# Decoder layer with two mixers: output products with whole weights, no idle products, and the gate product moved to GpSimd

**Profiler page.** The page is one execution under the profiler, slowest core; times in us unless marked ns, Lnnn a source line. Parts: engine busy times, 40 slices in busy tenths (PEclk is TensorE's granted clock), DMA queues, the critical chain, the costliest instruction groups (busy, mean ns, idle before and its releaser), DMA issues.

```text
span 609.5 us, 8795 instructions; the slowest of 8 cores (596.9 to 609.5 us)
## 1 busy us (share of the span) xinstructions
PE 549.2 (90%) x3326; PEld 426.4 (70%) x3326; DVE 408.1 (67%) x700; ACT 324.3 (53%) x522; POOL 260.9 (43%) x213
## 2 busy tenths in 40 slices
PE   3669999999999989979999988999999999997984
PEld 1235778888887867656777757877887878866773
DVE  1796568877798997768999867345455555535333
ACT  3633466674566445656777582624545445464332
POOL 0856342444244559996788817021010011034440
PEclk9779999999999999999999898999999999889999
DMA  8502336643665313221211011031112223024310
GB/s 206 193 0 70 104 109 180 172 127 111 171 177 142 96 45 89 75 103 43 59 44 53 1 41 44 8 119 45 42 45 51 51 95 87 1 69 139 105 34 34
DMA packets 38457, 51.49 MB, mean 84 GB/s; under 512 B 25552, under 2 KB 27024, under 8 KB 38416
## 3 DMA queue, kind: packets, MB, share of 16 engines
q1 hardware_dynamic: 38416, 50.94, 28.9%
HBM read 47.22 MB, written 3.70 MB: 84 GB/s over the span
## 4 chain that ended last, share of the span: by engine, by line
PE 53%; DVE 15%; POOL 13%; issue 7%; ACT 6%; DMA 4%; SPq 1%; ACTq 0%; DVEq 0%; POOLq 0%
PE pp L1544 12%; PE pp L1566 11%; POOL w_lo L624 7%; PE pair L1582 4%; PE pp L1692 3%; PE pair L1910 3%; DVE work L1089 3%; ACT w_hi L722 3%; PE pair L1892 2%; PE pair L1773 2%; PE pair L1646 2%; POOL dg_inv L455 2%; POOL zz L451 2%; PE pair L1917 2%; DMA w_raw<-in_w_q 2%
## 5 line engine op out<-in xcount | busy, mean ns | idle before, releaser
L624 POOL TENSOR_TENSOR w_lo<-w_raw,w_hi 128x1024 fp32r<-128x1024 f32 x28 | 69.0, 2465 | 173.6 <-ACT w_hi L722 173.6
L1544 PE MATMUL pp<-hT_hi,w_hi 128*128 128x512 f32 x256 | 106.3, 415 | 7.8 <-DVE hT_lo L1097 3.7
L1544 PE MATMUL pp<-hT_hi,w_lo 128*128 128x512 f32 x256 | 101.4, 396 | 0.0
L1544 PE MATMUL pp<-hT_lo,w_hi 128*128 128x512 f32 x256 | 101.1, 395 | 0.0
L1544 PEld LDWEIGHTS pp<-hT_hi,w_hi 128*128 128x128 f32 x256 | 48.6, 190 | 27.8 <-issue 7.6
L1310 DVE SCALAR_TENSOR_TENSOR work<-work,eglast,pair 128x128 f32<-128x128 f32 x48 | 16.6, 345 | 73.0 <-PE pair L1917 73.0
L1566 PE MATMUL pp<-hT_hi,w_hi 128*128 128x512 f32 x128 | 55.9, 437 | 3.3 <-DVE work L1153 2.1
L1544 PEld LDWEIGHTS pp<-hT_lo,w_hi 128*128 128x128 f32 x256 | 48.7, 190 | 10.8 <-issue 1.7
L1544 PEld LDWEIGHTS pp<-hT_hi,w_lo 128*128 128x128 f32 x256 | 48.8, 191 | 10.4
L1566 PE MATMUL pp<-hT_hi,w_lo 128*128 128x512 f32 x128 | 55.9, 437 | 0.0
L1566 PE MATMUL pp<-hT_lo,w_hi 128*128 128x512 f32 x128 | 53.5, 418 | 0.0
(11 more groups left out here) (255 smaller groups left out, 1336.6 us busy)
## 6 DMA issues: line engine op xcount, KB each, us to landing
grams<-in_xT SPq DMA_DIRECT2D x8, 512.0 KB, 11.4
w_raw<-in_w_k SPq DMA_DIRECT2D x8, 512.0 KB, 4.2
w_raw<-in_w_z SPq DMA_DIRECT2D x8, 512.0 KB, 5.0
work<-in_w_z SPq DMA_DIRECT2D x8, 512.0 KB, 3.6
work<-gc_rows SPq DMA_DIRECT2D x8, 512.0 KB, 6.4
w_raw<-in_w_x SPq DMA_DIRECT2D x8, 512.0 KB, 3.9
w_raw<-in_w_v SPq DMA_DIRECT2D x8, 512.0 KB, 3.7
w_raw<-in_w_o SPq DMA_DIRECT2D x8, 512.0 KB, 3.8
```

Source lines behind the costliest of these rows:

```text
L624: nc.gpsimd.tensor_tensor(w_lo[buf][:], w_raw[RAWS[unit][0]][:], w_hi[buf][:].bitcast(F32), ALU.subtract).then_inc(lo_split[buf], 1)
L1544: mm = nc.tensor.matmul(dst[:, cols], w[buf][:, d * P:(d + 1) * P], h[:, d, cols], start=(r == 0), stop=(r == PASSES * KT - 1))
```

**Old kernel.**

| | before |
|---|---|
| median of 3 runs | 608.33 us (608.33 to 613.98) |
| profiled execution's own time | 611.3 us |
| its span on the slowest core (core 7) | 609.5 us |
| spans of the 8 cores | 596.9 to 609.5 us |
| TensorE busy | 549.2 us (90%) |
| VectorE, ScalarE, GpSimd busy | 408.1, 324.3, 260.9 us |
| mean granted TensorE clock, core 7 | 0.967 |

**Computes.**

```python
h = rmsnorm(x, norm_w)
proj = h @ w_in                       # x-part, z gates, q, k, v, and the small b and a
xc = causal_dwconv(lru_x) + b
y_lru = gated_rmsnorm(rg_lru(xc), lru_z, w)              # 8 heads of 128
q, k, v = split(silu(causal_dwconv(dn_qkv)))             # q, k L2-normalised
def step(state, xs):                  # gated delta rule, chunk after chunk of one head
    v_new = u_i - w_i @ state
    o_i = (q_i * exp(gc_i)) @ state + attn_i @ v_new
    state = state * exp(g_last) + (k_i * exp(g_last - gc_i)).T @ v_new
y_dn = gated_rmsnorm(o, dn_z, dn_norm_w)                 # 8 heads of 128
y = concatenate([y_lru, y_dn])                           # 2048 wide: 16 units of 128
out = rmsnorm(x + y @ w_out, final_norm_w)
```

**Change tried.** All 16 output units now take whole float32 weights, which the DMA lays straight into buffers as they come free (`O_FREE` counts the heads that must have ended; three go to the weight buffers `w_raw`). The rounding and the subtraction of the output weights (`out_high`, `out_low`), the low part of y (`y_low`) and the idle products are gone. The products of the two chains lie next to each other, with both gaps behind them. The product of a delta head with its gate goes from VectorE to GpSimd, and the scaling with the reciprocal root from VectorE to ScalarE.

```diff
-O_PLAIN = 4
-O_SPLIT = {4: (5, 1), 5: (6, 1), 6: (6, 3), ...
-O_LOAD = [2, 3, 4, 5, 4, 4, 4, 5, 6, 6, 6, 7, 7, 7, 7, 8]
+O_LOAD = [2, 3, 4, 5, 2, 4, 5, 5, 5, 5, 6, 6, 7, 7, 7, 7]
+O_FREE = {0: 1, 1: 2, 2: 3, 3: 4, 7: 2, 8: 3, 9: 4, 10: 5, 11: 5, 12: 6, 13: 6, 14: 6, 15: 6}
+O_RAW = {4: 2, 5: 0, 6: 1}
...
 def load_o(n):
+    if n in O_FREE:
+        sp_eng.wait_ge(attn_done, O_FREE[n])
+    else:
+        before = RAWS["o", n][2]
+        sp_eng.wait_ge(lo_split[before[0]], before[1] + 1)
         sp_eng.wait_ge(h_turned, NH)
+    sp_eng.dma_start(o_whole[n], t["w_o"][o_head(n)]).then_inc(o_whole_in[n], 16)
...
# GpSimd
-                        for n in o_split(s, k):
-                            out_low(n)
+                        if k == 0 and s > 1:
+                            own_gate(s - 2)
+def own_gate(h):
+    pool.wait_ge(o_ready, h + 1)
+    pool.wait_ge(z_gated, 2 + h // 4 + 1)
+    nc.gpsimd.tensor_tensor(zcols(NH + h), o_sum, zcols(NH + h), ALU.mult).then_inc(o_scaled, 1)
...
# ScalarE
-                    for n in o_split(s, k):
-                        out_high(n)
+                    if k == 2 and s > 1:
+                        own_scale(s - 2)
+def own_scale(h):
+    act.wait_ge(o_rec, h + 1)
+    act.wait_ge(o_scaled, h + 1)
+    nc.scalar.activation(zcols(NH + h), zcols(NH + h), ACT.Copy, scale=small[:, 6, h:h + 1]).then_inc(dn_y, 1)
...
# VectorE
-    nc.vector.tensor_tensor(zcols(NH + h), o_sum, zcols(NH + h), ALU.mult).then_inc(o_scaled, 1)
-    nc.vector.tensor_scalar(zcols(NH + h), zcols(NH + h), small[:, 6, h:h + 1], None, ALU.mult)
-                    for n in o_turned_chunk(s, k - 1):
-                        y_low(n)
...
# TensorE, one half of a unit
-                    if n < O_PLAIN:
-                        mm = nc.tensor.matmul(out_ps[:, cols], y_whole(n), o_whole(n)[:, cols], ...)
-                    else:
-                        pe.wait_ge(o_low_done, n - O_PLAIN + 1)
-                        pe.wait_ge(y_lo_done, n - O_PLAIN + 1)
-                        for k, (y, w) in enumerate(((y_hi, o_hi), (y_hi, o_lo), (y_lo, o_hi))):
-                            mm = nc.tensor.matmul(out_ps[:, cols], y[n % 2], w(n)[:, cols], ...)
+                    pe.wait_ge(o_whole_in[n], 16)
+                    pe.wait_ge(y_done, n + 1)
+                    mm = nc.tensor.matmul(out_ps[:, cols], y_whole(n), o_whole[n][:, cols], ...)
...
-                    if (s, gap) >= IDLE_FROM and not o_turned(s, gap) and not o_multiplied(s, gap):
-                        keep_busy(s, gap)
...
                         if s > 0:
                             read(s - 1, HALF_NC + i)
-                        fill(s, 6 * i)
                         if s < NH and i > 0:
                             read(s, i)
+                        fill(s, 6 * i)
                         fill(s, 6 * i + 1)
                         if s > 0:
                             solve(s - 1, HALF_NC + i)
-                        fill(s, 6 * i + 2)
                         if s < NH:
                             solve(s, i)
+                        fill(s, 6 * i + 2)
                         fill(s, 6 * i + 3)
                         if s > 0:
                             carry(s - 1, HALF_NC + i)
-                        fill(s, 6 * i + 4)
                         if s < NH:
                             carry(s, i)
+                        fill(s, 6 * i + 4)
                         fill(s, 6 * i + 5)
```

More of the change, by code:

```diff
@@ L96 @@
 O_STEP = 1
-O_PLAIN = 4
-O_SPLIT = {4: (5, 1), 5: (6, 1), 6: (6, 3), 7: (6, 5), 8: (6, 7), 9: (7, 1), 10: (7, 3), 11: (7, 5), 12: (7, 7),
-           13: (8, 1), 14: (8, 3), 15: (8, 5)}
-O_LOAD = [2, 3, 4, 5, 4, 4, 4, 5, 6, 6, 6, 7, 7, 7, 7, 8]
+O_LOAD = [2, 3, 4, 5, 2, 4, 5, 5, 5, 5, 6, 6, 7, 7, 7, 7]
+O_FREE = {0: 1, 1: 2, 2: 3, 3: 4, 7: 2, 8: 3, 9: 4, 10: 5, 11: 5, 12: 6, 13: 6, 14: 6, 15: 6}
+O_RAW = {4: 2, 5: 0, 6: 1}
 V_SPLIT = 6
-IDLE_FROM = (7, 0)
 def o_head(n):
@@ L124, in o_turned_chunk @@
     return [n for n in range(O_UNITS) if (OUT[n][1], o_chunk(OUT[n][2])) == (slot, k)]
-def o_split(slot, k):
-    return [n for n in range(O_PLAIN, O_UNITS) if O_SPLIT[n] == (slot, k)]
 def o_bank(n):
@@ L168, in weight_places @@
         put(("v", h), h % 2, h % 2)
-    for n in range(O_PLAIN, O_UNITS):
-        raw = (n + 2) % 3
+    for n, raw in O_RAW.items():
         raws["o", n] = (raw, count[raw], last[raw])
-        last[raw] = ("o", n)
-        count[raw] += 1
     return places, raws
@@ L266, in build @@
         wg = [sb(f"wg{i}", [P, 2, P]) for i in range(2)]
-        y_split = sb("y_split", [P, 2, 2, P], F32R)
+        wab_split = sb("wab_split", [P, 2, P], F32R)
         ident, triu = (consts[:, i * P:(i + 1) * P] for i in range(2))
@@ L287, in build @@
         wab = keys[:, NH - 3, 0:KT * 2 * NH]
-        wab_hi, wab_lo = y_split[:, 0, 0, :], y_split[:, 0, 1, :]
-        y_hi, y_lo = ([y_split[:, i, j, :] for i in range(2)] for j in range(2))
+        wab_hi, wab_lo = wab_split[:, 0, :], wab_split[:, 1, :]
         w_raw = w_raw01 + [work[4]]
@@ L306, in build, with gram_space @@
         kd = [b[:].rearrange("p (c d) -> p c d", d=P) for b in (dg_blk, work[1], dg_blk1)]
[L307 to L318, removed]
+        def gram_space(h):
+            return grams[:, h].rearrange("p c i -> p (c i)")
+        o_whole = [keys[:, n, :] for n in range(4)] + [w_raw[O_RAW[n]][:] for n in range(4, 7)] \
+            + [gram_space(h) for h in range(1, 4)] + [keys[:, 4, :], gram_space(4), keys[:, 5, :], gram_space(5)] \
+            + [work[5][:], dg_blk1[:]]
         def y_whole(n):
             return grams[:, 0, n % 2, :]
-        x_own = keys[:, O_PLAIN, :]
+        x_own = work[3][:]
         final_w = dg_inv1[:]
-        out_junk = work[3][:]
+        out_junk = keys[:, 6, :]
         pp = [ps(f"pp{i}", [P, S]) for i in range(2)]
@@ L409, in build @@
             sem(n) for n in "attn_done o1_ready o_ready o_squared o_mean o_root o_rec o_scaled dn_y".split())
-        o_high_done, o_low_done, o_projected = sem("o_high_done"), sem("o_low_done"), sem("o_projected")
-        o_whole_in = [sem(f"o_whole_in{n}") for n in range(O_PLAIN)]
-        y_turned, y_hi_done, y_lo_done = sem("y_turned"), sem("y_hi_done"), sem("y_lo_done")
+        o_projected = sem("o_projected")
+        o_whole_in = [sem(f"o_whole_in{n}") for n in range(O_UNITS)]
+        y_turned, y_done = sem("y_turned"), sem("y_done")
         added, out_squared, out_mean, out_root, out_rec, normed = (
@@ L474, in _ @@
             def _(sp_eng):
[L475 to L479, removed]
-                    else:
-                        sp_eng.wait_ge(lo_split[before[0]], before[1] + 1)
                 def load(unit, src):
                     raw, _, before = RAWS[unit]
-                    raw_free(before)
+                    if before is not None:
+                        sp_eng.wait_ge(lo_split[before[0]], before[1] + 1)
                     if unit == q_unit(0):
@@ L490, in load_o @@
                 def load_o(n):
-                    if n < O_PLAIN:
[L492 to L497, removed]
+                    if n in O_FREE:
+                        sp_eng.wait_ge(attn_done, O_FREE[n])
+                    else:
+                        before = RAWS["o", n][2]
+                        sp_eng.wait_ge(lo_split[before[0]], before[1] + 1)
                         sp_eng.wait_ge(h_turned, NH)
-                    sp_eng.dma_start(w_raw[raw][:], t["w_o"][o_head(n)]).then_inc(w_in[raw], 16)
+                    sp_eng.dma_start(o_whole[n], t["w_o"][o_head(n)]).then_inc(o_whole_in[n], 16)
                 def decay_rows(h):
@@ L611, in _ @@
                     if s == 6:
-                        sp_eng.wait_ge(attn_done, O_PLAIN + 1)
+                        sp_eng.wait_ge(vo_ready, 2 * NH)
                         sp_eng.dma_start(x_own, t["x_own"]).then_inc(own_in, 16)
@@ L712, in _ @@
                             inverse(pool, nc.gpsimd, 1, INV_PRE[2] + k, INV_PRE[2] + k + 1)
+                own_gate(NH - 1)
             @block.scalar
@@ L722, in high @@
                     nc.scalar.activation(w_hi[buf][:], w_raw[raw][:], ACT.Copy).then_inc(hi_split[buf], 1)
[L724 to L733, removed]
                 def square(n):
@@ L908, in level64, with y_copy @@
                                          ACT.Copy, scale=-1.0).then_inc(level_act, 1)
-                def y_high(n):
+                def y_copy(n):
                     e = o_head(n)
@@ L915, in y_high @@
                         act.wait_ge(o_projected, n - 1)
-                    nc.scalar.activation(y_whole(n) if n < O_PLAIN else y_hi[n % 2], y_ps(n), ACT.Copy, scale=par[:, col:col + 1]) \
-                        .then_inc(y_hi_done, 1)
+                    nc.scalar.activation(y_whole(n), y_ps(n), ACT.Copy, scale=par[:, col:col + 1]).then_inc(y_done, 1)
                 def solution(h, k):
@@ L930, in own_read @@
                         .then_inc(o1_ready, 1)
+                def own_scale(h):
```

(32 more changed lines are left out.)

**After the run.** Run time went down by 0.76%.

| | before | after |
|---|---|---|
| median of 21 runs | 610.12 us | 606.21 us |
| ratio after/before, 95% interval | | 0.9924 (0.9905 to 0.9944) |
| slots 2 to 5, each | 25.5 us | 27.35 us |
| slot 6 on an undisturbed core | 23.05 us | 24.2 us |
| slot 7, slot 8 | 23.8, 21.3 us | 16.8, 15.4 us |

The change is faster by 0.8%, some 4.6 us, where 10 us were forecast. The time lies in the forecast range of 590 to 609 us. The ratio compares executions without a die at a lowered clock, so it is not the quotient of the two medians. The slot times are worked out from the trace: the distance from the start of one head's last product (`attn_done`) to that of the next head's. They agree on all eight cores within 0.05 us wherever the granted clock is 1.00.

The account below looks back on a forecast made before the run. In slots 7 and 8 the chain of waits was taken to run through TensorE's in-order products; shortening them to 17 and 15 us gives 13 us, less 2 to 3 held back for VectorE queueing: 598 us, range 590 to 609.

Parts of the forecast that it names:

- Slots 0 to 6 are packed with projections: Slots 0 to 6: packed with projections before and after the change, so their times should not move.
- The gate product on GpSimd and the scaling on ScalarE are not last: The two steps moved to GpSimd and ScalarE: claimed not to be last; no time was set against them.
- Both chains asking VectorE at once: Slots 7 and 8: queueing where both lanes now ask VectorE at once; 2 to 3 us of the gain held back.
- the sum of 13 us: Slots 7 and 8 without idle products: 17 us for 24 and 15 us for 21, together 13 us gained.
- The forecast slots of 17 and 15 us: Slots 7 and 8: chain products, ten output halves each at 0.86 us, turns and waiting make 17 and 15 us.
- priced at 13.8 us less what comes back as waiting: Slots 7 and 8: removing 32 idle products of 0.43 us frees 13.8 us of TensorE, part returning as waiting.
- 3.8 for 24 output halves: Output halves on TensorE: whole float32 takes 0.86 us against 0.70 in three passes; 24 halves add 3.8 us.
- The strongest way to the other side, the clock: Slots 7 and 8: TensorE waits more, clock falls to 1.2 GHz, about 620 us; slower by over 1%: chance 0.10.

**Why the prediction was wrong in size and right in direction.**

**The main cause.** The stretch the change is about gained what was forecast, and the stretches said not to move gave most of it back. (A slot is the stretch from the last product of one head to that of the next.) Slots 7 and 8 together went from 45.1 to 32.3 us, 12.8 less (forecast: 13). Slots 2 to 5 went from 25.5 to 27.35 us each, 7.4 more; slot 6 took 1.2 more on cores at full clock, and the stretch from the first chunk to the end of slot 1 went from 42.4 to 44.9 us on cores at full clock, 2.5 more. That leaves 1.7 us between undisturbed cores, and the fastest cores of the two profiles do differ by 1.4 us (596.9 and 595.5). Of the 11.1 us given back, the scaling of the delta heads on ScalarE took 5.9 (1.17 us in each of slots 2 to 5 and the 1.2 of slot 6), and the placing of the two chains' products next to each other (side by side), with both gaps behind them, 5.2 (0.68 us in each of slots 2 to 5 and the 2.5 ahead of them). This split holds when the scaling is undone first; in slots 2 to 5 undoing the order alone brought nothing. With the scaling of the delta heads put back on VectorE and the TensorE order of before, and everything else of the change kept, the kernel took 598.84 us, 0.9797 of the kernel before, and slots 2 to 5 were back at 25.50 us. The forecast had nothing for these 11.1 us. That the time still fell into the range of 590 to 609 us comes from the width of the range.

**Slots 0 to 6 are packed with projections and should not move: this step failed.** That TensorE is full there was taken to mean that nothing else matters there. TensorE was busy 24.5 of 25.5 us in a slot, but it runs in program order, and some of its products wait for a step of ScalarE or VectorE. The larger part, and the one that shows in the time of the slowest core, is the scaling by the reciprocal root, moved from VectorE to ScalarE: put back alone, it brought slots 2 to 5 from 27.35 to 26.18 us and the kernel to 599.53 us (0.9816). Ahead of it, in the changed kernel, ScalarE stood still 2.44 us for VectorE's reciprocal, with the copies that TensorE needs queued behind. With the same scaling on ScalarE two steps later the slots took 26.18 us as well, so it is the wait and its place, not the 0.4 us of work. The Trainium skill says in PSUM — Partial Sum Buffer, Engine vs sequencer instructions, that the queues of ScalarE, VectorE and GpSimd are strict first in, first out; the trace agrees: the copy into `zz`, which a TensorE product waits for and which did not depend on the scaling, started at 485.21 us, 0.02 us after the scaling ended.

**The gate product on GpSimd and the scaling on ScalarE are not last, so they cost nothing: half right.** The first is true in slots 2 to 5 (0.46 us on GpSimd, slots unmoved at 25.50 us with it). The second is true in slots 7 and 8, whose times are the same with the scaling on either engine (16.84 and 15.43 us), and false in slots 2 to 6.

**Both chains asking VectorE at once, 2 to 3 us held back for slots 7 and 8: a cost there is, but not there.** With the scaling on VectorE the side-by-side order costs 0.68 us in each of slots 2 to 5 (26.18 against 25.50 us), where it takes three projection products away from ahead of the second chain's read; and it saves 0.52 us in slot 7 (16.84 against 17.36). The stretch from the first chunk to the end of slot 1 took 44.9 to 50.5 us in the profiles with the chains side by side, and 42.4 to 44.5 in those with them apart; which wait makes up these 2.5 us was not traced. The two losses don't add: with the scaling on ScalarE slots 3 to 5 took 27.35 us side by side and 27.38 apart, because the path from a convolution tap on VectorE over the reciprocal, the scaling and the copy sets the time in both orders.

**Slots 7 and 8, the sum of 13 us: right at 12.8, over terms that were not all of the right size.** The forecast slots of 17 and 15 us were 16.8 and 15.4. The idle products (32 products whose result nothing uses) were priced at 13.8 us less what comes back as waiting. Beside whole weights, with the scaling and the order of before, putting them back took the two slots from 32.79 to 40.64 us, 7.85 more. Of the 6 us between, the trace without them shows 3.1 as idle time of TensorE; the rest is not accounted for.

Whole weights, no subtractions and the gate product on GpSimd together gave 4.5 us (45.1 to 40.64), and the side-by-side order the last 0.5. With the first three, and the idle products still in, TensorE's busy time in the two slots rose by 1.7 us (38.9 to 40.6), where the forecast added 3.8 for 24 output halves of 512 columns, of which 20 lie in these slots; its idle time fell from 6.2 us to none. Of the 6.2 us, 3.2 (1.77 in slot 7 and 1.44 in slot 8) came behind a VectorE step that stood still beside GpSimd's subtraction. Slot 8 before, core 3:

```profile
569.86 2.36 POOL L629 TENSOR_TENSOR hT_hi<-work,hT_hi 128x1024 fp32r<-128x1024 f32 x1 [4.29 <-ACT hT_hi L733]
...
569.98 2.39 DVE L1320 TENSOR_TENSOR zs<-work,zs 128x128 f32<-128x128 f32 x1
...
572.68 0.49 PE L1910 MATMUL pair<-work,grams 128*128 128x128 f32 x2 [1.44 <-DVE work L1299]
...
576.77 1.90 DVE L1333 TENSOR_SCALAR zs<-zs,small 128x128 f32<-128x128 f32 x1
```

The gate product (L1320) took 2.39 us there and 0.29 where no subtraction ran; the scaling (L1333), beside the next subtraction, took 1.90, and 0.29 in slots 2 to 4. The Trainium skill, SBUF — State Buffer, Who interferes with whom, says that a VectorE instruction with two SBUF inputs and a GpSimd instruction that reads SBUF contend for a port that one of them holds for its whole duration; the trace agrees, the gate product started 0.12 us after the subtraction of 2.36 us and lasted about as long. The change both removed the subtraction and moved the gate product off VectorE, and no run did one without the other, so what each is worth in slots 7 and 8 is not shown.

**The strongest way to the other side, the clock: it did not happen here, and did where one part of the change was made alone.** In the changed kernel the granted clock was 1.00 in slots 7 and 8, with TensorE busy 15.95 of 16.9 and 13.56 of 15.4 us. With only the idle products taken out of the kernel before, it fell to 0.84 in slot 7 and 0.91 in slot 8, the two slots gained 4.3 us, where beside whole weights the same products were worth 7.85, and the kernel took 607.99 us (0.9953). So the idle products did hold the clock in the kernel before; with whole weights, no subtractions and the gate product on GpSimd they were needless.

**What stays open.** Undisturbed cores explain 1.7 of the 4.6 us. The rest is not shown; spells at 1.2 GHz are a candidate, as the slowest cores of the two kernels have different ones. In the profile before, four of eight cores, among them the slowest, spent 27.3 us in slot 6 instead of 23.05, at a granted clock of 0.81. In the profile after none did, while five cores took 47.8 us and more from the first chunk to the end of slot 1, at 0.93 and below, instead of 44.9. In the profile of the kernel with the scaling back on VectorE and the chains apart again, four cores again had 27.3 us in slot 6, among them the three slowest. That may be why putting the chains apart, worth 4.7 us on cores at full clock (5.2 less the 0.5 of slot 7) and 3.2 us in the average span of a core (595.0 to 591.8), took the median only from 599.5 to 598.8 us. What decides which spell a core gets was not tried.

**What to carry to other kernels.**

When work moves to an engine "with time to spare", ask what it waits for and what stands behind it in that engine's order: here a wait of 2.4 us ahead of copies that TensorE needs cost 1.2 us in each of slots 2 to 6, and the same instruction two steps later cost nothing. A stage in which TensorE is 96% busy is not insensitive: it runs in program order, and a hole on the path that sets the time is paid once per slot. And where idle products hold the clock, look for the stalls that make them necessary before taking them out: their removal alone gave 4.3 us in the two last slots, and with the stalls gone 7.85.

**What was not expected of the hardware.**

The granted clock followed the stalls and not the presence of idle products as such. With only the idle products gone, TensorE was busy 18.1 of 21.7 us in slot 7 and 13.9 of 19.1 in slot 8, with VectorE steps of 2.3 and 2.4 us beside GpSimd's subtractions, and the clock fell to 0.50 for a stretch of 4 us. With the stalls gone too it stayed at 1.00 in both slots without any idle product. Spells at half clock also come and go by core: in the kernel with the scaling back on VectorE and the chains apart, four of eight cores took 27.3 us in slot 6 (clock 0.81) and four took 23.06 (1.00), in the same program and execution.
